# Spreading the conformer taps over waits, splitting branch and output weights on VectorE, and ordering the output projection by halves of its rows

## The edit

Three parts. First, the taps of cf_taps are taken in other portions (16, 4, then 4 + 4 and 4 + 3 in the first two head pairs before; 5, 3, 7, 2, then 2 + 5 and 2 + 5 now), three of them ahead of where they began, and late_columns(2) goes ahead of the V part's last quarter. Second, DVE makes every lo half from branch 4 on, the hi parts get a fifth place at 68 KB, place 5 of the ring moves from 68 to 160 KB (where cfo lies) and joins at wo 1, not at gate 10. Branch 4's hi and lo go ahead of the layernorm's z. Third, wo chunks hold halves of w_o's rows in the order kh, half, so that chunks 0 and 1 need only the first half of the merged input, and x1n is scaled and signalled in two halves.

```diff
-HI_SLOTS = 4
+HI_SLOTS = 5
...
-RAW_KB = (132, 140, 148, 80, 88, 68, 116, 124, 185, 20, 28, 177, 40, 169)
+RAW_KB = (132, 140, 148, 80, 88, 160, 116, 124, 185, 20, 28, 177, 40, 169)
...
-         ("gate", 6): 12, ("gate", 7): 11, ("gate", 10): 5,
-         ("branch", 6): 6, ("branch", 7): 7, ("wo", 0): 8, ("fi", 3): 9, ("fo", 0): 10}
+         ("gate", 6): 12, ("gate", 7): 11,
+         ("branch", 6): 6, ("branch", 7): 7, ("wo", 0): 8, ("wo", 1): 5, ("fi", 3): 9, ("fo", 0): 10}
...
-    return "ap" if kind in ("branch", "wo") and i % 2 else "ad"
+    return "ad"
...
-                elif CHUNKS[n] == ("gate", 10):
-
-                    sp.wait_ge(s_inv, 1)
+                elif CHUNKS[n] == ("wo", 1):
+
+                    sp.wait_ge(s_used, rank(WHERE["gate", 15], read_by_pe))
+                    sp.wait_ge(s_zcf, NB)
...
@@ PE, V part, and the K transposes behind it
                     if part == 1 and sub == 0:
                         pe.wait_ge(s_ownev, NB)
                         late_columns(1)
+                    if part == 1 and sub == 2:
+                        late_columns(2)
...
-            late_columns(2)
             pe.wait_ge(s_kn, 1)
...
@@ PE, output projection
-            for half in range(2):
-                for kh in range(2):
-                    pe.wait_ge(s_mTlo, kh + 1)
-                    mm = group3(bank(4 + half), mT_hi, mT_lo, "wo", 2 * half + kh, 4, start=kh == 0, stop=kh == 1,
-                                k0=4 * kh)
-                    mm.then_inc(s_used, 1)
-
-
-            pe.wait_ge(s_x1n, 1)
+            def merged_out(i):
+
+                kh, half = divmod(i, 2)
+                pe.wait_ge(s_mTlo, kh + 1)
+                group3(bank(4 + half), mT_hi, mT_lo, "wo", i, 4, start=kh == 0, stop=kh == 1,
+                       k0=4 * kh).then_inc(s_used, 1)
+
+            merged_turn(0)
+            merged_turn(1)
+            for i in range(4):
+                merged_out(i)
+
             for half in range(2):
+                pe.wait_ge(s_x1n, half + 1)
...
@@ ACT, branch stage
+            act.wait_ge(s_inv, 1)
+            chunk_hi("branch", 4)
             act.wait_ge(s_ln, 1)
...
-            chunk_hi("branch", 4)
+            chunk_hi("branch", 5)
             copy(z_hi[Z_NA][:, :, :], bank(6)).then_inc(s_zna, 1)
-            for i in range(5, 8):
+            for i in range(6, 8):
...
@@ DVE, taps
             late(3, macc)
+            cf_taps(5)
...
             for m in range(4, 8):
                 late(m, macc)
+                if m == 5:
+                    cf_taps(3)
+            cf_taps(7)
...
-            cf_taps(16)
...
-            cf_taps(4)
+            cf_taps(2)
...
@@ DVE, branch stage and behind
+            chunk_lo("branch", 4)
             dve.wait_ge(s_zcfhi, 1)
...
                 if n == 0:
-                    chunk_lo("branch", 4)
+                    chunk_lo("branch", 5)
...
-                if n == 3:
-                    chunk_lo("branch", 6)
-                if n == 5:
-                    chunk_lo("wo", 0)
+                if n in (2, 3):
+                    chunk_lo("branch", 4 + n)
+                if n in (4, 5):
+                    chunk_lo("wo", n - 4)
...
             chunk_lo("wo", 2)
-            chunk_lo("fi", 0)
+            chunk_lo("wo", 3)
...
-            ts(x1n[:, :], x1[:, :], rs[:, 2:3], None, ALU.mult).then_inc(s_x1n, 1)
-            chunk_lo("fi", 2)
+            for half in range(2):
+                t = slice(half * HALF, (half + 1) * HALF)
+                ts(x1n[:, t], x1[:, t], rs[:, 2:3], None, ALU.mult).then_inc(s_x1n, 1)
+            chunk_lo("fi", 0)
...
+                chunk_lo("fi", 1 + half)
...
@@ the chunks of w_o
-            c = _rows(w_o[:, i // 2 * HALF:(i // 2 + 1) * HALF], 4 * h, 4)
+            c = _rows(w_o[:, h * HALF:(h + 1) * HALF], 4 * (i // 2), 4)
```

19 lines of the change are left out of this document (5 added, 14 removed).

## What the kernel has to compute

```python
def conformer_branch(pd, conv_d, conv_d_b, ln_g, ln_b, w_d_out):
    a, g = jnp.split(pd, 2, axis=-1)
    u = dwconv(a * jax.nn.sigmoid(g), conv_d) + conv_d_b      # 31 taps, 512 channels
    return jax.nn.silu(layernorm(u, ln_g, ln_b)) @ w_d_out

def mixer(proj, attn, filt, ...):
    y_a = shortconv_branch(proj[..., OFF_A:OFF_Q], conv_a, w_a_out)
    y_na = attn @ w_na_out
    y_hy = hyena_branch(proj[..., OFF_HY:OFF_CF], conv_h, filt, hy_skip, w_h_out)
    y_cf = conformer_branch(proj[..., OFF_CF:OFF_G], conv_d, conv_d_b, ln_g, ln_b, w_d_out)
    g = jax.nn.sigmoid(proj[..., OFF_G:])
    merged = (g[..., 0 * D_MODEL:1 * D_MODEL] * y_a + g[..., 1 * D_MODEL:2 * D_MODEL] * y_na
              + g[..., 2 * D_MODEL:3 * D_MODEL] * y_hy + g[..., 3 * D_MODEL:4 * D_MODEL] * y_cf)
    return merged @ w_o

x = x + g1 * mixer(...)
x = x + g2 * swiglu(modulate(rmsnorm(x, g_norm2), sh2, sc2), w_ffn_in, w_ffn_out)
```

## Where the time went without the edit

| what | value |
|---|---|
| two timed runs | 608.07 and 624.84 us, median 616.45 |
| the profiled execution | 610.4 us |
| its span, core 2, the slowest | 608.6 us |
| spans of the other cores | 598.3 to 607.9 us |
| mean granted TensorE clock of the cores | 0.951 to 0.964 |
| PE, DVE, ACT, POOL busy | 534.2, 429.2, 216.3, 133.0 us |
| read from HBM | 123.80 MB |

### Its profile

One profiled execution on the slowest core, in us unless ns is written; L12 is line 12 of the kernel. 1 busy time (PEld: TensorE's weight loads), 2 busy tenths in 40 slices (PEclk: granted clock), 3 DMA queues, 4 the chain that ended last, 5 costly groups with the idle time before them and its releaser, 6 DMA issues.

```text
span 608.6 us, 6382 instructions; the slowest of 8 cores (598.3 to 608.6 us)
## 1 busy us (share of the span) xinstructions
PE 534.2 (88%) x2452; PEld 382.5 (63%) x2452; DVE 429.2 (71%) x622; ACT 216.3 (36%) x242; POOL 133.0 (22%) x78
## 2 busy tenths in 40 slices
PE   1576999999999999997568999999997687999996
PEld 0133778777687888884535763555565465788885
DVE  4869896777344988903996469852359975989884
ACT  3534430143242003013011112334447266777771
POOL 0000325212102353400003345045086330000000
PEclk9976999999999999998869899999999787999999
DMA  8993820041423122057922997993569898999920
GB/s 228 339 349 116 283 71 0 1 175 71 170 69 131 77 98 110 1 207 258 320 114 94 315 335 271 324 372 128 202 223 325 316 303 303 321 333 344 351 117 34
DMA packets 21120, 124.74 MB, mean 205 GB/s; under 512 B 2145, under 2 KB 4321, under 8 KB 7266
## 3 DMA queue, kind: packets, MB, share of 16 engines
q1 hardware_dynamic: 19072, 119.05, 56.6%
q10 hardware_dynamic: 2018, 5.29, 2.9%
HBM read 123.80 MB, written 0.52 MB: 204 GB/s over the span
## 4 chain that ended last, share of the span: by engine, by line
PE 72%; DVE 16%; DMA 6%; ACT 2%; issue 2%; SPq 1%; DVEq 0%; ACTq 0%
PE ps L708 14%; PE ps L709 14%; PE ps L710 14%; PE ps L798 8%; PE ps L720 7%; DMA mod_w<-in_w 4%; DVE cfo L1515 3%; DVE mrg L1718 2%; DMA raw<-in_w 2%; PE ps L628 2%; DVE raw_lo L1699 2%; PE ps L606 2%; PE ps L683 1%; PE ps L693 1%; PE ps L692 1%
## 5 line engine op out<-in xcount | busy, mean ns | idle before, releaser
L1699 DVE TENSOR_TENSOR raw_lo<-raw,raw_hi 128x2048 fp32r<-128x2048 f32 x37 | 85.5, 2313 | 12.6 <-ACT raw_hi L1058 11.0
L1058 ACT ACTIVATE raw_hi<-raw 128x2048 fp32r<-128x2048 f32 x41 | 78.4, 1913 | 24.9 <-PE ps L710 20.3
L798 PE MATMUL ps<-raw,ho 128*128 128x512 f32 x144 | 65.9, 610 | 2.6 <-DMA raw<-in_w 2.6
L708 PE MATMUL ps<-h_hi,whi 128*128 128x512 f32 x128 | 54.0, 422 | 7.4 <-DVE h_lo L1390 7.4
L720 PEld LDWEIGHTS ps<-ho,raw 128*128 128x128 f32 x384 | 48.6, 196 | 7.8 <-issue 5.7
L720 PE MATMUL ps<-ho,raw 128*128 128x130 f32 (+1 forms) x384 | 50.1, 290 | 1.2 <-DMA raw<-in_w 1.2
L709 PE MATMUL ps<-h_lo,whi 128*128 128x512 f32 x128 | 50.5, 395 | 0.0
L710 PE MATMUL ps<-h_hi,wlo 128*128 128x512 f32 x128 | 50.4, 394 | 0.0
L798 PEld LDWEIGHTS ps<-raw,ho 128*128 128x128 f32 x144 | 27.1, 194 | 35.4 <-issue 32.0
L551 POOL TENSOR_TENSOR zero<-zero 128x1 f32<-128x1 f32 x14 | 5.0, 355 | 187.3 <-PE ps L710 167.2
L708 PE MATMUL ps<-whi,h_hi 128*128 128x512 f32 x112 | 44.2, 395 | 0.0
(11 more groups left out here) (254 smaller groups left out, 1031.7 us busy)
## 6 DMA issues: line engine op xcount, KB each, us to landing
raw<-in_w SPq DMA_DIRECT2D x99, 1024.0 KB, 10.6
mod_w<-in_w SPq DMA_DIRECT2D x8, 1024.0 KB, 28.7
xr<-in_xc SPq DMA_DIRECT2D x8, 512.0 KB, 13.3
a_b<-in_bias ACTq DMA_DIRECT2D x8, 320.0 KB, 7.7
xr<-in_xc SPq DMA_DIRECT2D x1, 1024.0 KB, 11.0
modr<-in_gbias ACTq DMA_DIRECT2D x1, 1024.0 KB, 13.0
...
```

The costliest lines, as they stand in the source:

```text
L708: mmul(o, a_hi, b_hi, start=start, stop=False)
L798: mm = mmul(o, x[:, k0 + k, :], place[:, k * width:(k + 1) * width], start=start and k == 0, stop=stop and k == n - 1)
L1058: return nc.scalar.activation(o, i, f, **kw)
L1699: tt(raw_lo[SLOT[WHERE[kind, i]]][:, :], place[:, :], hi_place(kind, i)[:, :].bitcast(F32), ALU.subtract).then_inc(s_lod, 1)
```

## A guess before measuring

The chain was 72% PE and 16% DVE, so gains lay where PE idles and then runs at its lower clock. Terms +0.3 - 4.4 - 13.1 - 1.05 - 1.3 - 0.5 = -20.0 took 610.4 to 590.4 us, range 585 to 600.

## Measured

Faster: a run takes 2.9% less time than it did.

| what | value |
|---|---|
| the kernel before, ten timed runs | median 612.58 us (608.07 to 624.84) |
| the changed kernel, eleven timed runs | median 593.74 us (591.94 to 594.55) |
| ratio | 0.971, 95% interval 0.969 to 0.973 |
| predicted | 590.4 us, range 585 to 600 |
| the profiled execution of the changed kernel | 593.65 us, span 591.9 us on core 6, now the slowest |

The kernel is faster by 2.9% and the time lies in the range, 3.3 us above the number. In some executions of these kernels the cores of one die, or of both, run at a lower granted clock: the ratios leave these out, and where the profiled execution is one (place 5 back at gate 10, branch 2 and 3 on ScalarE and VectorE, the last experiment), lengths in the feed-forward net are of the other cores alone.

What follows compares the result with a forecast made beforehand.

Steps and rivals of the forecast that it cites:

- The likeliest case: Whole kernel: the forecast's own sum of -20.0 us, to 590.4 us, own range 586 to 598, chance 0.81.
- Term 1: V part to own 4: earlier column sums cost +0.3 us waiting for macc; q 1's wait and slow group go, -4.4.
- Term 2: Own 4 to row sum 0: the 10.62 us idle for utok and the slow clock behind it go, -13.1 us.
- Term 3: Head pair 0: two taps, not four, ahead of the a_pt copies; PE's wait before scores(1) goes, -1.05 us.
- Term 4: Branch stage: DVE work 6.3 us shorter, start 5.0 later, -1.3 us; ends -4 and +1.5.
- Term 5: Output projection and after: wo order gains nothing, a fifth hi place spares ffn_out(0) a wait, -0.5 us (0 to -1.5).
- A: Behind own 4: loads take the place of the idle, own 5 arriving 8.6 us late; 599.0 us, chance 0.08.
- B: Eight rounds of own chunk to strips: PE clock stays low, some 7 us a round; four give 618.4 us, chance 0.03.
- C: Branch stage: branch loads come late, branch 4 landing after 18.9 us; 602.0 us, chance 0.06.
- D: V part: DVE late, PE waits for macc two more wlo, 5.4 us; 595.5 us, counted within the forecast's range.

Runs made afterwards that it cites:

- the last experiment: Transposes of q two rounds sooner, on the kernel with place 5 at gate 10, POOL behind pair 2's norms, wo 1's lo behind mT_lo; no ratio.

## Review

### Why the prediction was right, and where it was not

**The time.** The likeliest case came true, and 590.4 was 3.3 us too low. As a sum for core 2, whose rows it was made from, it comes within 1.1: -21.1 against -20.0. Luck is in that: 2.2 in the first loads and 1.6 behind row sum 0, where nothing was forecast, cover the 2.0 lost in pair 2 and the 0.9 missing in the branch stage. But the metric is the slowest of eight cores. Core 2 gave up that place to core 6, which gained only 8.4, since it had little of the wait for q 1 to lose and got 5.3 us at own 8, where it had not waited before. 610.4 to 593.65 is 16.8.

**Term 1, early column sums (+0.3, -4.4).** The wait for macc, my reason for the +0.3, is not there: late 5 was done before the PE asked, and none of the halves of wlo that I added came through. The cost was another one, 0.95 on every core: the sums used to lie in a wait for ScalarE's v_tok, and I moved them out of that cover without asking what they cost in the open. -4.4 was -4.6 on core 2 and -3.4 as a mean: the wait and the slow group were not on all cores. Undoing it alone shows both: 1.0 back in the V part, 3.0 lost ahead of own 4.

**Term 2, the long idle (-13.1).** -13.1, and shown twice: the portions alone bring 13.2 back, late_columns(2) alone 0.2.

**Term 3, the head pairs (-1.05).** The -1.05 is -1.1. The step that failed is the sentence beside it: "The five taps behind the copies are off the path; s_cf comes some 5 us later, and what waits for it (POOL's first weights, the first layernorm sum) is wanted by the PE only behind the pairs and in pair 2." What waits for it is POOL, and I asked when its product is wanted, not what it runs beside. Five us later, POOL's halves of branch 0 and 1 lie on the norms of pair 2, and the second norm takes 4.75 us. Price +2.0, on all cores, shown by undoing the portions, and by holding POOL back. The Trainium skill (SBUF — State Buffer, "Who interferes with whom") says that of the VectorE instructions tensor_scalar too can enter a mode that takes the port pair shared with GpSimd, and then one blocks the other for a whole instruction. The trace agrees: a TENSOR_SCALAR with one SBUF tensor took 4.75 beside a raw_lo of 4.76, 0.69 alone. I had weighed this section for the taps only, where nothing came of it.

**Term 4, the branch stage (-1.3).** -0.4 on core 2, -0.5 as a mean. In size both halves came close on core 2: 22.3 from the first product to the last sum (predicted 21.7, before 28.0), the first product 5.4 later (predicted 5.0). The first is right for its reason: all sums take 0.69. The second is luck. I added a layernorm that ends 3.5 later and 1.5 for branch 4, as if one stood behind the other. The layernorm did end 3.9 later, but it decided next to nothing: on all cores of this kernel and of the six runs with the same order, also where it ended 5 to 11 us before VectorE could go on, the first product came 4.26 to 4.31 us behind ScalarE's hi of branch 4, that is, behind its load. I also took the five lo halves ahead of the last sum as given; wo 1's alone is worth 2.2.

**Term 5, the tail (-0.5).** -1.1 as a mean, within its -1.5. The half microsecond ahead of ffn_out(0) went, 0.56, and comes back with four hi places (0.57). The turns of x1n come 1.1 sooner, 0.3 of it for the pieces; some 0.6 is lost again in the projection, around it and in the first ffn_in.

**The rivals.** A (loads): the loads were in time where I priced it, at own 5, and the price at own 8 was paid through another cause: a load held back by a wait, with idle DMA engines beside it, and not a full DMA queue. B (the clock): it stayed at 1.00 from 285 to 296 on core 2, with waits of 0.5 and 0.7 around; in the rounds it fell on core 6 at own 8. C: branch 4 took 6.4 us to land on core 2, issued at 430.14, and up to 8.2 elsewhere, so C's price is not there; but its mechanism is, as the first product waits for this load on every core. D: no wait for macc.
